# Eight gate and up blocks of the second FFN pass moved in among the last down stages of the first; the closing tile handled in halves

**Trace summary.** The page is one execution under the profiler, slowest core; times in us unless marked ns, Lnnn a source line. Parts: engine busy times, 40 slices in busy tenths (PEclk is TensorE's granted clock), DMA queues, the critical chain, the costliest instruction groups (busy, mean ns, idle before and its releaser), DMA issues.

```text
span 891.6 us, 13856 instructions; the slowest of 8 cores (882.6 to 891.6 us)
## 1 busy us (share of the span) xinstructions
PE 818.9 (92%) x4546; PEld 425.2 (48%) x4604; DVE 372.5 (42%) x699; ACT 224.4 (25%) x446; POOL 178.7 (20%) x286
## 2 busy tenths in 40 slices
PE   0699869999999999999999999799999999999996
PEld 0345435554555554444455555344444455465552
DVE  1442764785688557724132233212331232322323
ACT  2245234433453234212101110011121121111211
POOL 1741134443452255300011010000100000100001
PEclk9999979999999999999999999899999999999999
DMA  9999302752461777995889799830130030120301
GB/s 218 239 181 173 59 25 76 227 170 73 128 192 61 119 161 166 190 197 142 177 193 184 188 207 159 233 113 2 47 142 1 24 142 1 52 92 1 142 1 71
DMA packets 94680, 110.70 MB, mean 124 GB/s; under 512 B 21842, under 2 KB 76498, under 8 KB 94612
## 3 DMA queue, kind: packets, MB, share of 16 engines
q1 hardware_dynamic: 51780, 69.70, 26.0%
q0 software_dynamic: 37936, 26.74, 22.7%
q10 hardware_dynamic: 4896, 13.37, 4.1%
HBM read 96.36 MB, written 35.72 MB: 148 GB/s over the span
## 4 chain that ended last, share of the span: by engine, by line
PE 78%; DMA 10%; DVE 6%; issue 3%; ACT 1%; POOL 1%; SPq 0%; DVEq 0%; ACTq 0%; POOLq 0%
PE pb L454 56%; PE pb L614 17%; DMA x_s<-xr 3%; DMA w_in<-w_in 2%; DMA xr<-x 2%; PE pT L471 2%; DMA xin<-x 2%; PE pb L568 2%; DMA xr<-x_s 1%; DVE oT L768 1%; DVE rm L814 1%; DVE Ccp L777 1%; DVE u L850 0%; ACT junk L627 0%; DVE ra L812 0%
## 5 line engine op out<-in xcount | busy, mean ns | idle before, releaser
L454 PE MATMUL pb<-h2T,gu 128*128 128x384 bf16 (+1 forms) x1760 | 325.8, 347 | 0.4 <-DVE xr L917 0.4
L454 PEld LDWEIGHTS pb<-h2T,gu 128*128 128x128 bf16 x1760 | 172.1, 98 | 152.6 <-issue 0.9
L931 DVE TENSOR_TENSOR aT<-pb,sgg 128x384 bf16<-128x384 f32 (+1 forms) x110 | 67.2, 611 | 233.3 <-PE pb L454 231.5
L731 ACT ACTIVATE sgg<-pb 128x384 bf16<-128x384 f32 (+1 forms) x110 | 58.6, 533 | 329.1 <-PE pb L454 329.1
L454 PE MATMUL pb<-h1T,w_in 128*128 128x512 bf16 x496 | 116.8, 382 | 0.8
L614 PE MATMUL pb<-wdnB,aT 128*128 128x512 bf16 x464 | 102.1, 379 | 0.6
L981 POOL TENSOR_SCALAR ms<-ss 128x1 f32<-128x1 f32 x51 | 13.4, 263 | 420.0 <-ACT junk L627 418.8
L454 PE MATMUL pb<-w_in,h1T 128*128 128x512 bf16 x371 | 91.9, 396 | 4.9 <-DMA w_in<-w_in 3.3
L938 DVE TENSOR_TENSOR xr<-pb,xr 128x512 f32<-128x512 f32 x68 | 46.8, 691 | 115.6 <-PE pb L614 104.1
L454 PEld LDWEIGHTS pb<-h1T,w_in 128*128 128x128 bf16 x512 | 48.8, 98 | 52.8 <-issue 1.4
L614 PEld LDWEIGHTS pb<-wdnB,aT 128*128 128x128 bf16 x476 | 46.6, 98 | 55.8
(11 more groups left out here) (101 smaller groups left out, 657.9 us busy)
## 6 DMA issues: line engine op xcount, KB each, us to landing
xr<-x_s SPq DMA_DIRECT2D x34, 512.0 KB, 6.2
xr<-x SPq DMA_DIRECT2D x19, 512.0 KB, 5.6
x_s<-xr ACTq DMA_DIRECT2D x17, 512.0 KB, 6.6
x_s<-xr SPq DMA_DIRECT2D x17, 512.0 KB, 5.1
y<-xr SPq DMA_DIRECT2D x17, 512.0 KB, 2.7
xin<-x SPq DMA_DIRECT2D x14, 512.0 KB, 4.5
w_in<-w_in POOLq DMA_DIRECT2D x7, 1024.0 KB, 32.9
gu<-w_gate POOLq DMA_DIRECT2D x11, 512.0 KB, 9.7
```

The lines of the kernel that those rows point to most:

```text
L454: ins = pe.matmul(bk[:, 0:N], lhsT=lhsT, rhs=rhs, start=(i == 0), stop=(i == len(chunks) - 1))
L731: act.activation(out=sgg[n % 2][:, 0:N], in_=bk[:, 0:N], func=AF.Silu).then_inc(free_sem(("f", g, fc, 0)), 1)
L931: dve.tensor_tensor(out=aT[:, a_slot(g, fc), 0:N], in0=bk[:, 0:N], in1=sgg[FO[g, fc] % 2][:, 0:N], op=ALU.mult).then_inc(free_sem(("f", g, ...
```

**Starting point.**

- time, median of 3 runs: 892.77 us
- time of the profiled execution: 893.32 us
- its span, slowest core (core 0): 891.6 us
- spans of the eight cores: 882.6 to 891.6 us
- mean granted TensorE clock, core 0: 0.981
- TensorE busy: 818.9 us (92%)
- VectorE, ScalarE, GpSimd busy: 372.5, 224.4, 178.7 us
- share of TensorE in the chain that ended last: 78%
- HBM read and written: 96.36 and 35.72 MB

**Task.**

```python
h2 = rmsnorm(x, norm2_g)                                            # D_MODEL = 1024
x = x + (jax.nn.silu(h2 @ w_gate) * (h2 @ w_up)) @ w_down           # D_FF = 2816
...
y_prompt = rmsnorm(hp, norm_f_g)
y_sample = rmsnorm(hs, norm_f_g)
```

**Patch.** In the stage list the first 16 `F` stages of group 5 (eight chunks, a gate and an up block each) move ahead of `D4`: six go between the stores of group 3 and the residual loads of group 4, ten between those loads (with the second half of `wdnB` behind them, paced by the latest `F`) and `D4`. Group 5's residual loads stay behind `D4` and its stores, now with four `F5` stages ahead of them. The slots of `aT` for the second pass become chunk modulo 16, so the moved chunks land in slots 8 to 15. For the closing tile (SMP, the last to be finished) the square, the scaling and the store are done in two halves of 512 columns, with the two sums of squares added on GpSimd.

```diff
+CLOSING = FFN[-1][-1]
...
-              "D2*6 L0 T2*3 F4*6 I3*3 W1 F4*10 D3*6 T3*3 I4*3 W1 D4*6 T4*3 ")
+              "D2*6 L0 T2*3 F4*6 I3*3 W1 F4*10 D3*6 T3*3 F5*6 I4*3 W1 F5*10 D4*6 T4*3 ")
...
     for g in range(5, 10):
         n = len(PASSES[g])
-        text += "F%d*2 " % g + ("U%d " % (g - 1) if g > 5 else "") + "F%d*%d I%d*%d F%d*8 " % (g, 2 * NFB - 10, g, n, g)
+        if g == 5:
+            text += "F5*4 I5*4 F5*%d " % (2 * NFB - 20)
+        else:
+            text += "F%d*2 U%d F%d*%d I%d*%d F%d*8 " % (g, g - 1, g, 2 * NFB - 10, g, n, g)
...
-        ss = sb(st, "ss", [3 * NT])
+        ss = sb(st, "ss", [3 * NT + 1])
...
-            return NFA * (g % 2) + fc if g < 5 else fc - NFA
+            return NFA * (g % 2) + fc if g < 5 else fc % (2 * NFA)
...
                     drained(act, ("d", g, k, 0))
-                    drained(act, ("d", g, k, 1))
-                    square(2, EO[t], t, xr[k][:, :])
+                    if t == CLOSING:
+                        act.wait_ge(*prior.pop())
+                        for half in range(2):
+                            drained(act, ("d", g, k, half))
+                            part = slice(half * 512, (half + 1) * 512)
+                            c = 2 * NT + t if half == 0 else 3 * NT
+                            act.activation(out=junk[:, part], in_=xr[k][:, part], func=AF.Square, scale=1.0 / 32.0,
+                                           accum_out=ss[:, c:c + 1]).then_inc(sq_done[2], 1)
+                    else:
+                        drained(act, ("d", g, k, 1))
+                        square(2, EO[t], t, xr[k][:, :])
...
-                    dve.scalar_tensor_tensor(out=xr[k][:, :], in0=xr[k][:, :], scalar=rstd[:, c:c + 1], in1=gfb[:, :],
-                                             op0=ALU.mult, op1=ALU.mult).then_inc(y_done, 1)
+                    for part in (slice(0, 512), slice(512, 1024)) if t == CLOSING else (slice(0, 1024),):
+                        dve.scalar_tensor_tensor(out=xr[k][:, part], in0=xr[k][:, part], scalar=rstd[:, c:c + 1],
+                                                 in1=gfb[:, part], op0=ALU.mult, op1=ALU.mult).then_inc(y_done, 1)
...
+                elif stage == "E" and T[k] == CLOSING:
+                    c = 2 * NT + CLOSING
+                    pool.wait_ge(sq_done[2], NT)
+                    mark(pool.tensor_scalar(out=ms[:, c:c + 1], in0=ss[:, c:c + 1], scalar1=EPS, scalar2=None, op0=ALU.add))
+                    settle()
+                    pool.wait_ge(sq_done[2], NT + 1)
+                    mark(pool.tensor_tensor(out=ms[:, c:c + 1], in0=ms[:, c:c + 1], in1=ss[:, 3 * NT:3 * NT + 1], op=ALU.add))
+                    settle()
+                    pool.tensor_tensor(out=rstd[:, c:c + 1], in0=ms[:, c:c + 1], in1=mhalf[:, 0:1],
+                                       op=ALU.pow).then_inc(rs_done[2], 1)
...
-                    sp.dma_start(out=y_d[t * 128:(t + 1) * 128, :], in_=xr[k][:, :]).then_inc(y_out[k], 16)
+                    if t == CLOSING:
+                        sp.dma_start(out=y_d[t * 128:(t + 1) * 128, 0:512], in_=xr[k][:, 0:512]).then_inc(y_out[k], 16)
+                        sp.wait_ge(y_done, EO[t] + 2)
+                        sp.dma_start(out=y_d[t * 128:(t + 1) * 128, 512:1024], in_=xr[k][:, 512:1024]).then_inc(y_out[k], 16)
+                    else:
+                        sp.dma_start(out=y_d[t * 128:(t + 1) * 128, :], in_=xr[k][:, :]).then_inc(y_out[k], 16)
```

More of the change, by code:

```diff
@@ L1188, in sync_program @@
             for s in range(4):
-                sp.wait_ge(y_out[s], 16 * sum(s < len(T) for T in FFN))
+                sp.wait_ge(y_out[s], 16 * (sum(s < len(T) for T in FFN) + int(s == FFN[-1].index(CLOSING))))
             for q in (cvp_out, cvs_out, rp_out):
```

**Predicted.** TensorE was taken to bound the kernel where the change acts. From 892.8 us, 8.0 us (wait and slow matmuls) and 0.8 us (closing tile) came off, giving 884.0 us, range 881.5 to 887.5 us.

**After the run.** The kernel now needs 0.85% less time.

| | before | after |
|---|---|---|
| time, median | 892.4 us | 884.5 us |
| ratio, 95% interval | | 0.9915 [0.9897, 0.9932] |
| time of the profiled execution | 893.32 us | 886.44 us |
| its span, slowest core (core 0 in both) | 891.6 us | 884.6 us |
| spans of the eight cores | 882.6 to 891.6 us | 873.4 to 884.6 us |

One of the four runs before took 1,039.4 us, far above the other three; the medians count it, the ratio leaves it out.

The account below looks back on a forecast made before the run.

Parts of the forecast that it names:

- The stop goes, 5.45 us: Last down stages of the first pass: TensorE's 5.45 us wait for a free PSUM bank should go.
- The slow stretch goes too, 2.5 us: Sixteen matmuls behind the wait, 5.97 us at a lower clock, should return to 0.217 us each, saving 2.5 us.
- The sum of the two, 8.0 us: Wait plus slow matmuls in the last down stages: 5.45 + 2.5 = 8.0 us, all on the chain.
- Where the loads go out: Group 4's residual loads: ten moved blocks, 17.4 us, lie behind them, more than the 10.64 us VectorE waited.
- When the weight goes out: Second half of the second-pass down weight: issued behind the loads, about 10 us later, over 30 us before first use.
- the cushion: Moved blocks before the last down stage: ten of them, 17.4 us of TensorE work, lie behind the residual loads.
- the later weight: Second half of the down weight, sharing DMA engines with the residual loads before, is issued behind them, about 10 us later.
- The closing tile, 0.8 us: End of the kernel: 0.5 us from the halved square and 0.3 us from the smaller last store.
- The way to a slower kernel: Transfers still crowd, D4 waits as before, the second pass's first down stage waits too: about 895 us; no separate chance.

**Why the prediction was right.**

Forecast 884.0 us, measured 884.5 us, ratio 0.9915 [0.9897, 0.9932]. The forecast took 8.8 us off 892.8 us; the medians lie 7.9 us apart, from 892.4 us. **The main cause:** in the last down stages of the first pass TensorE no longer stands still for group 4's residuals. On the slowest core the stop was 5.45 us, and the sixteen matmuls behind it ran in 5.97 us instead of 3.61, at a granted clock down to 0.50; after the change neither is in the trace, on any core. With only the blocks moved and the closing tile left whole the ratio was 0.9911 [0.9895, 0.9927].

- **The stop goes, 5.45 us.** Right. D4 runs in one piece, 10.31 us, as D3 does.
- **The slow stretch goes too, 2.5 us.** Right; measured against sixteen matmuls at full clock it was 2.4 us. This term is over a quarter of the 8.8 us and stands under no wait: it is found only by dividing a row's time by its count (5.97/16 = 0.37 us against 0.217) and confirmed by the granted clock. The Trainium skill, "TensorE: Matmul & The Clock Gate", Part 1, gives the gate an idle state at half rate and a busy state at full rate, and says that activity releases the throttle; the 0.50 and 1.00 of the traces agree. At this place in all runs, stops of 4.5 to 6.9 us were always followed by slow matmuls, stops up to 1.75 us never, and from 2.24 to 2.92 us it went either way, 5.30 us or 3.61 us for the sixteen.
- **The sum of the two, 8.0 us, is all on the chain.** Right: from the start of D3 to the end of the last matmul core 0 lost 7.95 us. That its two parts measure 5.45 + 2.4 = 7.8 us leaves 0.1 us without a name. It did not show whole in the profiled span, 7.0 us shorter, because that execution reached D3 1.8 us later, in a part that the change does not touch.
- **Where the loads go out.** Wrong, without harm. I counted only the ten blocks listed behind the loads as their cover, 17.4 us. SyncE waits for no gate or up block, so the loads went out 1.5 us after D3 ended, and 26.3 us of TensorE's work lay between their issue and D4. Of that only about 6.9 us was needed: with four blocks ahead of D4 and the weight early, seven cores had no stop and one 0.23 us, while with two blocks 1.35 to 2.92 us were left.
- **When the weight goes out.** Mis-sized. I said about 10 us later than before. GpSimd paces it by the latest gate or up block listed ahead of it, here the sixth of group 5, so it went out 21.4 us after the start of D3 instead of 0.6 us, that is 20.7 us later. That cost nothing, as it still had 47.7 us until its first use.
- **What the two do to each other.** I named both the cushion and the later weight and let the sum rest on the pair. The runs showed that they overlap: each alone brings most or all of the gain. With the weight asked for early and the blocks moved, stores and loads took 8.0 us each on the slowest core, about as before, and TensorE waited on no core (ratio 0.9920 [0.9896, 0.9944]). With no block moved and only the weight asked for later, stores landed in 2.6 us and loads in 6.4 us, the stop shrank to between nothing and 1.44 us and the clock held (ratio 0.9928 [0.9912, 0.9943]). The Trainium skill, "DMA: Bandwidth & Descriptors", Issuing engines are not separate DMA queues, says that transfers run on the same 16 engines and interleave whoever starts them. The trace before agrees: from 545 to 566 us on core 0, the packets of the software queue, which carries the weight, took 76.8% of the 16 engines' time, those of the hardware queue, which carries the stores and loads, 25.3%.
- **The closing tile, 0.8 us.** Right: 0.45 us from the half square and 0.43 us behind it, 0.88 us. I had 0.5 and 0.3. In the times alone this part is not shown, its ratio being 0.9987 [0.9970, 1.0005]; only the trace resolves it. The last store's issue lay 3.4 us before the end of the span when it carried 512 KB, and 2.9 us with 256 KB; scaling in two halves gives 0.14 us of that back. By the fit in the Trainium skill, "DMA: Bandwidth & Descriptors", Anatomy of one DMA, 256 KB less is worth an estimated 0.6 us. The fit is for transfers that GpSimd issues, SyncE issues these, and the measured 0.5 to 0.6 us agrees with it.
- **The way to a slower kernel,** late loads again and a stop in group 5's first down stage, about 895 us: not seen. Twelve blocks (20.9 us) instead of 28 (48.5 us) now lie between D4 and D5, group 5's first down stage; its loads went out by 602 us, D5 began at 617.11 and ran without a wait.

**What to carry to other kernels.**

When one engine stops for a load, list every transfer in flight between the load's trigger and its landing: moving one that is not needed yet, here a weight, can be worth nearly as much as finding other work to fill the wait (here ratios of 0.9928 and 0.9911), and costs one word in the schedule. If work is moved instead, the size of the stop says how much: 6.9 us of work removed stops that had been 4.5 to 6.9 us, all but 0.23 us on one core, and the rest of the 27.8 us bought nothing that was measured. A stop costs more than its own length when matmuls behind it run slow, so divide the next row's time by its count before pricing it.

**What the runs showed of the hardware.**

Three things that I had not expected. The fall of TensorE's clock behind a stop is not decided by the stop's length alone: in one execution of the kernel with two blocks ahead of D4, a core slowed down after 2.24 us and another kept full speed after 2.64 us; what else decides was not tried. Nor did the longer stops bring the longer slow stretches: the sixteen matmuls took 6.51 us behind the shortest stop of the kernels with no block moved and the weight early, 4.50 us, and 4.96 us behind the longest, 6.86 us. The clock can fall after TensorE has begun to work again: on core 1 of the kernel with two blocks ahead of D4 the granted clock was still 1.00 in the stretch that holds most of the 2.92 us stop, and 0.57 in the next, with TensorE busy throughout.

```profile
568.00:572.00 4.00, 1.23 (x6) 0.61 (x7) 1.35 (x3) 0.00 (x0) 0.00 (x0) 1.00 0.71 242
572.00:576.00 4.00, 4.00 (x13) 1.50 (x11) 1.92 (x3) 0.00 (x0) 0.00 (x0) 0.57 0.69 277
```

And 512 KB stores took nearly three times as long, 7.4 to 8.0 against 2.6 to 3.0 us over the eight cores, beside one 1,792 KB weight load from another queue, while the loads, 7.3 to 9.4 against 4.6 to 6.3 us, suffered less.
